# SiLU as one activation, and inverse roots as a power on GpSimd, in a hybrid SSD and short-convolution layer

## The diff under test

SiLU becomes one ScalarE activation in place, on the full convolution instead of its half, so the halved parameters and the VectorE jobs fall away. The square roots on ScalarE and the reciprocals on VectorE become, on GpSimd, a multiply and add and then a power of -0.5, in order with GpSimd's other work: behind the low parts of the unit named in `root_at`.

```diff
@@ scalar: the convolved tile, the own rows, z and the short convolution's gate
-                    if i:
-                        act.wait_ge(silu_s, i)
-                    a_.activation(th[:], cv[:, i % CV, :], ACT.Tanh).then_inc(tanh_s, 1)
+                    a_.activation(cv[:, i % CV, :], cv[:, i % CV, :], ACT.Silu).then_inc(silu_s, 1)
...
-                        a_.activation(c_th[:], c_own[:, i % 2, :], ACT.Tanh).then_inc(own_act, 1)
+                        a_.activation(c_own[:, i % 2, :], c_own[:, i % 2, :], ACT.Silu).then_inc(c_ready, 1)
...
-                    a_.activation(tz[:], ow[o % 2][:], ACT.Tanh, scale=0.5).then_inc(own_act, 1)
+                    a_.activation(dst, ow[o % 2][:], ACT.Silu).then_inc(o_free[o % 2], 1)
@@ scalar: the roots
-                    a_.activation(y_rstd[:, i:i + 1], sq[:, i:i + 1], ACT.Sqrt, bias=eps[:, 1:2], scale=1.0 / GW
-                                  ).then_inc(rms_s, 1)
...
-            act.wait_ge(fin_s, 7)
-            a_.activation(rstd_e, mv_e[:, 1:2], ACT.Sqrt, bias=eps[:, 0:1]).then_inc(sqrt_s, 1)
@@ gpsimd
+            def inverse_root(out, var, scale, eps, root, done):
+                roots[0] += 1
+                g_.tensor_scalar(ms[:, 0:root], var, scale, eps, ALU.mult, ALU.add).then_inc(var_s, 1)
+                pool.wait_ge(var_s, roots[0])
+                g_.tensor_tensor(out, ms[:, 0:root], mhalf[:, 0:root], ALU.pow).then_inc(done, 1)
+            def x_rstd(half):
+                cs = slice(CH // 2 * half, CH // 2 * (half + 1))
+                pool.wait_ge(ln_s, 3 * CH // 2 * (half + 1))
+                inverse_root(rstd[:, cs], mv[:, cs, 1], 1.0, LN_EPS, CH // 2, root_s)
+            def y_root(g):
+                pool.wait_ge(sq_s, g + 1)
+                inverse_root(y_rstd[:, g:g + 1], sq[:, g:g + 1], 1.0 / GW, RMS_EPS, 1, y_rstd_s)
             pool.wait_ge(par_in_s, 16)
+            x_rstd(0)
             for n in range(2):
                 split_lo(n)
+            x_rstd(1)
             for p, f in enumerate(u_order):
...
+            root_at = {unit[("WA", 2 * g)]: g for g in range(GROUPS - 2)}
+            root_at[unit[("WA", 2 * GROUPS - 3)]] = GROUPS - 2
+            root_at[unit[("WA", 2 * GROUPS - 1)]] = GROUPS - 1
             for n in range(2, n_units):
                 if not lo_by_vector(n) and n not in whole_units:
                     split_lo(n)
+                if n in root_at:
+                    y_root(root_at[n])
...
+            pool.wait_ge(fin_s, 7)
+            inverse_root(rstd_e, mv_e[:, 1:2], 1.0, LN_EPS, 1, root_s)
@@ vector
-                elif kind == "silu":
-                    tile = cv[:, i % CV, :]
-                    dve.wait_ge(conv_s, 3 * (i + 1))
-                    dve.wait_ge(tanh_s, i + 1)
-                    v.scalar_tensor_tensor(out=tile, in0=th[:], scalar=1.0, in1=tile, op0=ALU.add, op1=ALU.mult
-                                           ).then_inc(silu_s, 1)
...
-                elif kind in ("Z", "SG"):
-                    dst = (sz if kind == "Z" else q)[:, HALF * i:HALF * (i + 1)]
-                    dve.wait_ge(own_act, own_tanhs.index(job) + 1)
-                    v.scalar_tensor_tensor(out=dst, in0=tz[:], scalar=1.0, in1=ow[o % 2][:], op0=ALU.add, op1=ALU.mult
-                                           ).then_inc(o_free[o % 2], 1)
...
-                    if b == 0:
-                        dve.wait_ge(rms_s, g + 1)
-                        v.reciprocal(y_rstd[:, g:g + 1], y_rstd[:, g:g + 1]).then_inc(y_rstd_s, 1)
```

More of the change, by code:

```diff
@@ L93, in schedule @@
     jobs = [("first", 0), ("lo", ("P", 2, 0)), ("lo", ("C", 0, 0)), ("lo", ("SCC", 0, 0)), ("tap", 0), ("tap", 1),
-            ("conv", 0), ("dt", 0), ("conv", 1), ("silu", 0), ("silu", 1), ("P", 2), ("dtT", 0), ("Q", 2), ("T", 0),
[1 row of a table added]
             ("tap", 2), ("C", 0), ("decay", 0), ("SCC", 0), ("lo", ("SCX", 0, 0)), ("hi", ("P", 3, 0)),
-            ("conv", 2), ("silu", 2), ("Z", 0), ("T", 1), ("SCX", 0)]
[1 row of a table added]
     for i in range(3, 3 * GROUPS - 1):
@@ L99, in schedule @@
         jobs += [("P", i)] + (between.get(i, []) if r else [("A", g - 1)]) + [("Q", i), ("T", i - 1), ("tap", i)]
-        jobs += own[i][0] + [("conv", i), ("silu", i)] + own[i][1]
+        jobs += own[i][0] + [("conv", i)] + own[i][1]
         jobs += [("mod", m) for m in gate_mods.get(i, ())] + [(("state", "y", "yT")[r], g - 1)]
@@ L105, in schedule @@
     jobs += [("P", i), ("yT", g - 1), ("A", g), ("Q", i), ("tap", i), ("hi", ("WA", 2 * g - 1, 0)), ("conv", i),
-             ("rms", g - 1), ("T", i - 1), ("silu", i), ("WA", 2 * g - 2), ("GT", 0), ("T", i), ("WA", 2 * g - 1),
+             ("rms", g - 1), ("T", i - 1), ("WA", 2 * g - 2), ("GT", 0), ("T", i), ("WA", 2 * g - 1),
              ("state", g), ("WB", 0), ("y", g), ("WB", 1), ("yT", g), ("WB", 2), ("rms", g), ("WA", 2 * g), ("mix", 0),
@@ L225, in build @@
     c_own = place("c_own", [P, 2, P])
-    c_th = place("c_th", [P, P])
     win_lo = place("win_lo", [P, 2, WIN])
@@ L237, in build @@
     par = place("par", [P, N_PAR])
-    half_w = place("half_w", [P, B_MOD])
+    mhalf = place("mhalf", [P, CH])
+    ms = place("ms", [P, CH])
     heads_row = place("heads_row", [P, 3 * HEADS])
@@ L292, in build @@
     o_free = [S("o_free0"), S("o_free1")]
-    half_s = S("params_halved")
-    ln_s, sqrt_s, rstd_s = S("ln_steps"), S("deviation"), S("rstd_ready")
+    ln_s, var_s, root_s, rstd_s = S("ln_steps"), S("variance_and_eps"), S("inverse_root"), S("rstd_ready")
     xn_act, xn_vec = S("x_normed_act"), S("x_normed_vec")
@@ L299, in build @@
     ulo_vec, um_vec = S("u_lo_by_vector"), S("u_masked_by_vector")
-    tap_s, conv_s, tanh_s, silu_s = S("first_tap"), S("taps_added"), S("conv_tanh"), S("tile_ready")
+    tap_s, conv_s, silu_s = S("first_tap"), S("taps_added"), S("tile_ready")
     dt_sum_s, dts, dta, exp_a_s = S("dt_parts_added"), S("dt_steps"), S("dt_act_steps"), S("exp_a_ready")
     bo_s = S("b_own_copied")
-    win_s, own_act, c_s, v_s = S("window_lo_copied"), S("own_tanh"), S("c_steps"), S("v_steps")
+    win_s, c_s, c_ready, v_s = S("window_lo_copied"), S("c_taps"), S("c_ready"), S("v_steps")
     am_s = S("am_ready")
     st_s, m_s, comb_s, sq_s = S("state_copied"), S("m_ready"), S("combine_steps"), S("squared")
-    rms_s, y_rstd_s = S("y_rms"), S("y_rstd_ready")
+    ms_s, y_rstd_s = S("y_mean_square"), S("y_rstd_ready")
     yhi_s = S("y_hi_written")
@@ L315, in build @@
     win_count = win_jobs.index
-    own_tanhs = [job for job in jobs if job[0] in ("C", "Z", "SG")]
-    tanh_jobs = [job for job in jobs if job[0] in ("Z", "SG", "GT")]
     scx_before = {job: sum(k == "SCX" for k, _ in jobs[:n]) for n, job in enumerate(jobs)}
@@ L498, in split_hi @@
                     a_.copy(hi_unit(n), raw_unit(n)).then_inc(hi_done, 1)
[L500 to L503, removed]
             def normalise(c):
-                act.wait_ge(rstd_s, 2 * (c // (CH // 2)) + 2)
+                act.wait_ge(rstd_s, c // (CH // 2) + 1)
                 a_.activation(xt[:, c, :], xt[:, c, :], ACT.Identity, bias=shift_x[:, c:c + 1],
@@ L521, in u_fill @@
                 a_.copy(u2[:, 0, kt, HALF * t:HALF * (t + 1)], uf[:, p % 2, :]).then_inc(uhi_s, 1)
-            act.wait_ge(consts, 2)
-            x_deviation(0)
             for c in range(CH // 2):
@@ L529, in _ @@
                 u_fill(p)
-            x_deviation(1)
             for c in range(CH // 2, X_BY_SCALAR):
@@ L564, in _ @@
                     a_.activation(cv[:, i % CV, :], pair[i % 2][:], ACT.Identity,
-                                  bias=half_w[:, CONV_B + ct:CONV_B + ct + 1],
-                                  scale=half_w[:, 4 * ct + 3:4 * ct + 4]).then_inc(tap_s, 1)
+                                  bias=par[:, CONV_B + ct:CONV_B + ct + 1],
+                                  scale=par[:, 4 * ct + 3:4 * ct + 4]).then_inc(tap_s, 1)
                     if jobs[jobs.index(job) + 1][0] not in ("SCC", "SCX"):
@@ L603, in _ @@
                     if kind == "C":
-                        act.wait_ge(c_s, 6 * i + 5)
-                        a_.activation(c_th[:], c_own[:, i % 2, :], ACT.Tanh).then_inc(own_act, 1)
+                        act.wait_ge(c_s, 4 * (i + 1))
+                        a_.activation(c_own[:, i % 2, :], c_own[:, i % 2, :], ACT.Silu).then_inc(c_ready, 1)
                 elif kind in ("Z", "SG"):
[L607 to L611, removed]
+                    dst = (sz if kind == "Z" else q)[:, HALF * i:HALF * (i + 1)]
                     wait_used(act, job)
-                    a_.activation(tz[:], ow[o % 2][:], ACT.Tanh, scale=0.5).then_inc(own_act, 1)
+                    a_.activation(dst, ow[o % 2][:], ACT.Silu).then_inc(o_free[o % 2], 1)
                 elif kind == "GT":
@@ L639, in _ @@
                     a_.activation(yt[:], y_g[:, i % 2, :], ACT.Square, accum_out=sq[:, i:i + 1]).then_inc(sq_s, 1)
-                    act.wait_ge(sq_s, i + 1)
```

(50 more changed lines are left out.)

## The computation

```python
u = layer_norm(x) * (1 + scale) + shift          # shift, scale, gate from c @ w_mod
proj = u @ w_in
z, xbc, dt_raw, sc_b, sc_c, sc_x, sc_g = split(proj)
xbc = silu(causal_depthwise_conv(xbc, conv_ssm_w, conv_ssm_b))     # 4 taps
xs, bm, cm = split(xbc)
dt = softplus(dt_raw + dt_bias)
y = ssd_chunked_scan(xs * dt, dt * a_head, bm, cm) + d_skip * xs   # 8 groups
y = y * silu(z)
y = y * rsqrt(mean(y * y, per group) + RMS_EPS) * ssm_norm_w
y_a = y @ w_branch_a
y_b = (silu(sc_g) * sc_b * causal_depthwise_conv(sc_c * sc_x, conv_sc_w)) @ w_branch_b
g_a, g_b = split(sigmoid(u @ w_gate + b_gate))
out = layer_norm(ALPHA * x + gate * ((g_a * y_a + g_b * y_b) @ w_out), ln_g, ln_b)
```

## The kernel as it stood

| | |
|---|---|
| median of 3 runs | 570.17 us |
| profiled execution | 570.34 us, span 568.5 us |
| TensorE (PE) busy | 524.0 us, 92% |
| weight loads (PEld) busy | 429.5 us, 76% |
| VectorE (DVE) busy | 340.2 us, 60% |
| ScalarE (ACT) busy | 259.0 us, 46% |
| GpSimd (POOL) busy | 368.7 us, 65% |
| chain that ended last | PE 72%, DVE 9%, DMA 8%, POOL 4%, ACT 3% |

### Its profile

The page is one execution under the profiler, slowest core; times in us unless marked ns, Lnnn a source line. Parts: engine busy times, 40 slices in busy tenths (PEclk is TensorE's granted clock), DMA queues, the critical chain, the costliest instruction groups (busy, mean ns, idle before and its releaser), DMA issues.

```text
span 568.5 us, 7320 instructions; the slowest of 8 cores (561.0 to 568.5 us)
## 1 busy us (share of the span) xinstructions
PE 524.0 (92%) x2588; PEld 429.5 (76%) x2588; DVE 340.2 (60%) x477; ACT 259.0 (46%) x346; POOL 368.7 (65%) x488
## 2 busy tenths in 40 slices
PE   0388999999999999997999999999999999998994
PEld 0366869888888888886887888888888888886541
DVE  4899577862665275673565467657273636637535
ACT  1646666445354554623455346343733464355120
POOL 1537534878688878947887279738954797595210
PEclk9998999999999999999899999999999999999998
DMA  8995051565425553429437152734431445339680
GB/s 249 342 341 161 7 179 26 159 186 184 150 64 180 162 181 118 148 75 235 155 112 221 45 173 82 193 122 149 141 119 55 168 118 195 96 111 270 198 273 37
DMA packets 25190, 87.81 MB, mean 154 GB/s; under 512 B 2753, under 2 KB 3009, under 8 KB 24130
## 3 DMA queue, kind: packets, MB, share of 16 engines
q1 hardware_dynamic: 25154, 87.35, 49.0%
HBM read 86.81 MB, written 0.52 MB: 154 GB/s over the span
## 4 chain that ended last, share of the span: by engine, by line
PE 72%; DVE 9%; DMA 8%; POOL 4%; ACT 3%; issue 2%; SPq 1%; DVEq 0%; ACTq 0%
PE pair L1085 13%; PE pair L1087 13%; PE pair L1086 13%; PE ow L1236 5%; PE tb L1269 4%; PE ow L1085 4%; PE ow L1087 3%; PE ow L1086 3%; PE ow L1110 3%; POOL w_lo L675 3%; DMA xt<-x 3%; DVE acc_m L741 3%; PE tb L1227 3%; DMA raw<-w_units 3%; DVE cv L859 2%
## 5 line engine op out<-in xcount | busy, mean ns | idle before, releaser
L675 POOL TENSOR_TENSOR w_lo<-raw,w_hi 128x256 fp32r<-128x256 f32 x420 | 316.2, 790 | 141.3 <-ACT w_hi L498 141.2
L1085 PE MATMUL pair<-u,w_hi 128*128 128x512 f32 x384 | 156.0, 406 | 7.7 <-issue 4.0
L1087 PE MATMUL pair<-u,w_lo 128*128 128x512 f32 x384 | 152.4, 397 | 0.0
L1086 PE MATMUL pair<-u,w_hi 128*128 128x512 f32 x384 | 151.9, 396 | 0.0
L498 ACT CAST w_hi<-raw 128x1024 fp32r<-128x1024 f32 x109 | 111.9, 1047 | 67.2 <-DMA raw<-w_units 66.1
L859 DVE SCALAR_TENSOR_TENSOR cv<-pair,half_w,cv 128x1023 f32<-128x1023 f32 (+2 forms) x72 | 92.1, 1279 | 11.0 <-ACT cv L564 9.3
L1085 PEld LDWEIGHTS pair<-u,w_hi 128*128 128x128 f32 x384 | 73.5, 192 | 23.8 <-issue 6.5
L1087 PEld LDWEIGHTS pair<-u,w_lo 128*128 128x128 f32 x384 | 73.3, 191 | 15.9
L1086 PEld LDWEIGHTS pair<-u,w_hi 128*128 128x128 f32 x384 | 73.6, 192 | 14.6 <-issue 0.2
L573 ACT ACTIVATE th<-cv 128x1024 f32<-128x1024 f32 x24 | 25.4, 1060 | 76.3 <-DVE cv L859 74.6
L892 DVE TENSOR_TENSOR xw<-tb,wdec 128x512 f32<-128x512 f32 x32 | 20.8, 686 | 54.0 <-PE tb L1227 54.0
(11 more groups left out here) (182 smaller groups left out, 687.5 us busy)
## 6 DMA issues: line engine op xcount, KB each, us to landing
raw<-w_units SPq DMA_DIRECT2D x116, 512.0 KB, 3.6
w_sc<-w_mod SPq DMA_DIRECT2D x8, 1024.0 KB, 24.5
raw_tail<-w_units SPq DMA_DIRECT2D x12, 512.0 KB, 7.4
xt<-x SPq DMA_DIRECT2D x8, 512.0 KB, 12.3
wm<-w_mod_gate SPq DMA_DIRECT2D x8, 512.0 KB, 7.2
bg_row<-rows SPq DMA_DIRECT2D x3, 256.0 KB, 5.4
lng_b<-rows SPq DMA_DIRECT2D x1, 512.0 KB, 8.1
lnb_b<-rows SPq DMA_DIRECT2D x1, 512.0 KB, 9.1
```

Of the source, the lines that this page charges most:

```text
L675: last = g_.tensor_tensor(lo_unit(n)[:, j, cs], raw_unit(n)[:, j, cs], hi_unit(n)[:, j, cs], ALU.subtract)
L1085: mm(bank, s_hi, m_hi, start=start, stop=False)
L1086: mm(bank, s_hi, m_lo, start=False, stop=False)
L1087: return mm(bank, s_lo, m_hi, start=False, stop=stop)
```

## Timing with the edit

The edit hardly moved the run time (+0.45%).

The changed kernel takes 573.25 us (median of 14 runs) against 570.01 us before (14 runs beside it). The ratio is 1.0045, with a 95% interval of 1.0023 to 1.0066: 2.6 us slower by the ratio, 3.2 us by the medians. Two of the 14 executions were several per cent longer, at a lower granted clock on some cores, and do not enter the ratio; without them the median after is 573.0 us. The profiled execution took 574.86 us; its slowest core is core 7, with a span of 573.1 us.

The account below looks back on a forecast made before the run. TensorE was taken to set the pace for most of the kernel, with loads setting the start. 570.2 us less 2 for the middle plus 2.4 for the end gave about 570.5 us, range 566.5 to 574.5.

Parts of the forecast that it names:

- the two terms at the end: Inverse roots of groups 6 and 7, behind the low part of the second unit: each about 1.2 us later, 2.4 us together.
- At the start I count nothing: Start: loads of x and of the modulation weights set the time, so the change was given no cost or gain there.
- strongest rival: Start: GpSimd waits for all x statistics before its first low parts; about 577 us; slower by over 1% had chance 0.11.
- The 2 us for the middle: Middle: removing VectorE's half of each SiLU may shorten transpose waits and ease GpSimd-VectorE interference; a gain of 2 us.
- The bound: Middle, 70 to 500 us: TensorE is busy 424.45 of 430 us, so the gain is at most 5.6 us.
- The 2.4 us for the end: Near the end: roots of groups 6 and 7 on GpSimd come about 1.2 us later each, 2.4 us together.
- not 0.5: End: allowance of 0.5 us for the root's two small GpSimd operations, as no row had a power on GpSimd.
- I count no gain: ScalarE table reloads: those for square roots go, but exponentials and SiLU now alternate, so no gain was counted.

## Review

### Why the prediction was right, and which of its steps failed

The main cause of the 2.6 to 3.2 us is the inverse root of the layer norm of x, which the change moved from ScalarE and VectorE to GpSimd. With that root alone put back the kernel took 570.49 us, 1.0008 times the kernel before (0.9989 to 1.0027), and the last column sums of the modulation started at 60.85 us instead of 63.5 us.

- The forecast was no change, at 570.5 us with a range of 566.5 to 574.5 us. The kernel took 573.25 us, inside the range, and 0.45% slower. The number held with some luck: a term of 2.95 us at the start was missing, the width of the range covered it, and the two terms at the end came near their sum although one of them did not act as forecast.
- **"At the start I count nothing" was the step that failed.** It held that the loads of x and of the modulation weights set the time there. They do up to the last statistics of x; from there VectorE's own chain (root, shift, normalisation, 24 modulation products) does, and it grew. The products themselves took as long as before, 27.9 against 27.8 us. On the slowest core after, VectorE waits 1.42 us for GpSimd's multiply-add and power (0.19 and 1.02 us). Then its shift of 128x4 takes 1.21 us; on the same core it took 0.77 us before and 0.16 us with the root back. Its two normalisations take 2.50 us instead of 1.54 us, because GpSimd's low parts of the input now run at that moment: with the root moved behind two of them VectorE was alone, and they took 0.16 and 1.53 us. From the last statistics to the modulation sums it was 2.6 us before (median of eight cores) and 5.1 us after; the last column sums came 2.95 us later.
- The forecast had named this way as its strongest rival, with the low parts held back by the wait for the statistics and a power of microseconds, at 577 us. The mechanism was right, its size about 3 us and not the 6.5 us of 577 less 570.5. It should have been a term of the sum: the order of GpSimd's instructions in the diff was enough to see it. With the root moved behind two low parts the collision there was gone, but the time stayed at 572.99 us, so neither of these two orders on GpSimd is free.
- **The 2 us for the middle were right.** From the last column sums to the last product of the decay exponents, it shrank from 439.25 to 437.5 us (medians), and with SiLU alone and all roots as before it was 437.45 us. The bound held: from 70 to 500 us TensorE stood still for 5.6 us on the slowest core before, and for 2.4 us in the median of eight; after, the median was 0.8 us. The forecast took as many small VectorE operations to go from the own rows as from the tiles, which are 24; there are 14. That the gain comes by way of less contention is argued, not shown.
- **The 2.4 us for the end were about right in total (1.65 + 0.4), but composed otherwise.** The forecast put the roots of groups 6 and 7 about 1.2 us later each, as each stands behind a low part. For group 7 that held: the root behind the low part cost 1.55 us (2.32 to 3.86 us from the last high part to the mix); the two GpSimd operations and their handover took 0.81 us, from 544.31 to 545.12 us, and not 0.5. For group 6 the step failed. The root came 0.65 us later and not 1.2, and hardly because of its place: the low part ended 2.44 us after the high part, while the sum of squares that the root needs was there only after 2.77 us, against 1.36 us before, as ScalarE now loads a table for the SiLU first. The last normalisation, not in the sum, lost 0.4 us.
- **"I count no gain" from tables was right in sign, short in size.** Table loads went from 19 to 25, 1.28 us each. They do not show in the middle: with 34 loads, SiLU alone, it was 437.45 us, and with 25, the x roots back, 437.2 us. At group 6, where ScalarE's load stands on the chain to the root, they are why the root on GpSimd is the better place once SiLU needs a table of its own: with every root on ScalarE and VectorE the first use of the root came 4.67 us after the high part, with GpSimd 3.9 us.

So in one profiled execution of each kernel the SiLU gained 1.75 us in the middle, the tables and the roots at the end took 2.05 us (0.65, 1.55 and 0.4 us where each step was read by itself), and the x root lost 2.95 us. With the roots of x, group 7 and the last normalisation put back the kernel took 568.51 us, 0.9947 times the kernel before beside it (0.9921 to 0.9973).

### What to carry to other kernels

A small operation moved to an engine that works in order takes its place in that queue: write down what it must wait for, what then waits behind it, and which other engine will be at work when that is released. A chain of short steps at the start or the end, where TensorE is not yet or no longer full, can pass a delay on almost whole, as the 2.5 us of the x root show; the full middle gave back 1.75 us, where TensorE had stood still for 2.4 us (medians). Put such an operation where its engine is free when the input arrives and where nothing behind it collides when released. At group 6 GpSimd was done with its low part before the input came, and the root came 0.77 us earlier than on ScalarE and VectorE, which needed a table load for it. At group 7 the input waited for the low part. At x GpSimd stood waiting for the input, and the work behind the root collided with VectorE. And look again at a step that shares an engine with the changed one: the new SiLU table load delayed the input of a root that the change had moved elsewhere.

### What the runs showed of the hardware

A VectorE operation can last as long as a run of GpSimd operations beside it. In the kernel before, on core 2, GpSimd and VectorE from the timeline:

```profile
235.80 7.69 POOL L675 TENSOR_TENSOR w_lo<-raw,w_hi 128x256 fp32r<-128x256 f32 x11
...
238.03 5.54 DVE L909 TENSOR_SCALAR c_own<-win,half_w 128x128 f32<-128x128 f32 x1
```

An operation of 128x128 whose median is 0.37 us took 5.54 us and ended at 243.57 us, 0.08 us after GpSimd's run of low parts. The 1.21 us shift after the change ended at 32.27 us, as the low part beside it (32.25). The Trainium skill, GPSIMD Engine Reference, section Specifications, says that GpSimd shares its SBUF interfaces with VectorE and contends with VectorE instructions that have two SBUF inputs or run in a two-port mode; the trace agrees as far as the two were slow together, at 1.21 against 0.16 us and 2.50 against 1.54 us. No trace shows in which mode VectorE ran.

In the kernel before, three of eight cores had such a hold, in which this operation took over 4.6 us, with middles of 439.4, 444.4 and 443.5 us; after the change the longest was 0.63 us. But one core of the run with the x roots back had a hold of 6.68 us and a middle of 437.7 us, so the hold alone does not lengthen the middle.

TensorE's granted clock near the end was lowered on more cores where TensorE waited longer for the root of group 6. After waits of 1.8 to 1.95 us (medians) its mean from 510 to 535 us was below 1.00 on five of eight cores, in both kernels that have this root on ScalarE and VectorE beside the new SiLU; after waits of 0.3 to 1.2 us it was so on one of eight cores in four kernels and on three in a fifth. Core by core the two do not go strictly together. On core 2 of the kernel with SiLU alone it fell to 0.50, the level of 1.2 GHz, in a wait of 1.96 us.

The power on GpSimd took 0.54 us for one column and 1.02 us for four, and 0.93 us for one column while VectorE was at work on large tiles. A table load of ScalarE is 1.28 us in these traces. The Trainium skill, ScalarE: Activation LUTs, section What ACT_TABLE_LOAD costs, gives 1283 ns and a drain of 1380 ns more for each switch; the trace agrees with the first number and shows no drain, as here on core 7 after, where the load begins 0.01 us after the rounding before it and the SiLU 0.02 us after its load:

```profile
515.24 1.06 ACT L495 CAST w_hi<-raw_tail 128x1024 fp32r<-128x1024 f32 x1 [3.35 <-DMA raw_tail<-w_units]
...
516.31 1.28 ACT L560 ACT_TABLE_LOAD   x1
...
517.61 1.06 ACT L560 ACTIVATE cv<-cv 128x1024 f32<-128x1024 f32 x1
```
